# Gates carried with the gathered rows, and a rearranged tail, in a transformer block with 64 experts

## What was changed

The 64 gates of each token are stored behind its row h in DRAM, so a row is 1088 wide, and a gather brings them along. GpSimd picks the column of the block's expert into `gate_column`, and ScalarE's copy out of PSUM scales by it. The selection of gates by slot falls away. In the tail all eight tiles of h and shared rows are loaded and combined before the first sum, the expert rows are added with plain additions, all input products come ahead of the gate products and are kept in SBUF, and the last tile's gate part is done in two halves, its residual on the vector engine.

```diff
-            sp.wait_ge(down_done, n_routed + SHB)
-            sp.wait_ge(y_st, n_routed * 16 + SHB * 16)
...
+            for t in range(3):
+                sp.dma_start(pt_sb[t], p_t[t]).then_inc(pt_in[t], 16)
+            sp.wait_ge(dn_free, NE)
+            sp.wait_ge(y_st, SHB * 16)
+            for t in range(NT):
+                ts = slice(t * P, (t + 1) * P)
                 if t >= 2:
-                    sp.wait_ge(o_rdy, t - 1)
...
+                    sp.wait_ge(a_rdy, t - 1)
+                for dst, src in ((acc[t], h1_d[ts, 0:D]), (ysh[t % 2], y_d[ts, :])):
+                    sp.dma_start(dst, src).then_inc(row_in[t % 2], 16)
+            for t in range(3, NT):
+                sp.wait_ge(t_rdy, n_routed * 2 + (T_ALL + 2) + t - 2)
+                sp.dma_start(pt_sb[t % 3], p_t[t]).then_inc(pt_in[t % 3], 16)
...
+            def own_gates(i, gathered, r):
+
+                pool.wait_ge(x_got[i], gathered)
+                e1 = pool.value_load(tab[0:1, bass.ds(r + (SHB + 1), 1)], min_val=1, max_val=NE)
+                pool.tensor_copy(gcol[:, bass.ds(r + 3, 1)], xg[i][:, bass.ds(e1 + (D - 1), 1)]).then_inc(gcol_rdy, 1)
...
-                pool.wait_ge(t_rdy, r * 2 + (T_ALL + 4))
-                pool.sem_inc(go, 1)
                 with pool.If(odd < 1):
+                    own_gates(0, r * 8 + 16, r)
+                    pool.wait_ge(gcol_rdy, r + 3)
+                    pool.wait_ge(t_rdy, r * 2 + (T_ALL + 4))
+                    pool.sem_inc(go, 1)
                     gather(0, column, r + 4)
...
-                act.activation(y_sb, lg[1][:, :], ACT.Copy).then_inc(y_out, 1)
+                act.wait_ge(gcol_rdy, g - (SHB - 2))
+                act.activation(y_sb, lg[1][:, :], ACT.Copy, scale=gcol[:, bass.ds(g - (SHB - 2), 1)]).then_inc(y_out, 1)
...
+            for t in range(NT):
+                turn_out2(ppT)
+                act.wait_ge(p_mm, t + 1)
+                for c in range(2):
+                    act.activation(pp[:, t, c * 512:(c + 1) * 512], pa[c][:, :], ACT.Copy).then_inc(pp_rdy, 1)
...
             pe.wait_ge(ple_in, 16 * 5)
+            for t in range(NT):
+                pe.wait_ge(pt_in[t % 3], 16 * (t // 3 + 1))
+                turn2([pt_sb[t % 3][:, j * P:(j + 1) * P] for j in range(2)])
+                pe.wait_ge(t_out, base + tu[0])
+                if t:
+                    pe.wait_ge(pp_rdy, 2 * t)
+                for c in range(2):
+                    for k in range(2):
+                        m = pe.matmul(pa[c][:, :], ppT[:, k, :], wpp[:, k, c * 512:(c + 1) * 512],
+                                      start=(k == 0), stop=(k == 1))
+                m.then_inc(p_mm, 1)
             pe.wait_ge(y_out, n_routed + SHB)
...
-            gates_by_slot()
...
+            def last_half(c):
+
+                t, h = NT - 1, slice(512 * c, 512 * (c + 1))
+                if c == 0:
+                    dve.wait_ge(m_rdy, t)
+                    dve.wait_ge(g_half, 1)
+                    dve.tensor_tensor(zt[:, h], lg[t % 2][:, h], bp[:, h], ALU.add).then_inc(z_rdy, 1)
+                    dve.wait_ge(o_st[t % 2], 16 * (t // 2))
+                    dve.wait_ge(pp_rdy, 2 * NT)
+                else:
+                    dve.wait_ge(g_mm, t + 1)
+                    dve.tensor_tensor(zt[:, h], lg[t % 2][:, h], bp[:, h], ALU.add).then_inc(z_rdy, 1)
+                dve.wait_ge(s_rdy, t + 1 + c)
+                dve.tensor_tensor(ot[t % 2][:, h], zt[:, h], pp[:, t, h], ALU.mult).then_inc(m_rdy, 1)
+                dve.wait_ge(m_rdy, t + 1 + c)
+                dve.tensor_tensor(ot[t % 2][:, h], ot[t % 2][:, h], acc[t][:, h], ALU.add).then_inc(o_half, 1)
...
             for t in range(NT):
-                a = acc[t % 3]
-                dve.wait_ge(row_in[t % 3], 48 * (t // 3 + 1))
-                link(dve.scalar_tensor_tensor(a, a, ALPHA, ysh[t % 3], ALU.mult, ALU.add))
+                dve.wait_ge(row_in[t % 2], 32 * (t // 2 + 1))
+                dve.scalar_tensor_tensor(acc[t], acc[t], ALPHA, ysh[t % 2], ALU.mult, ALU.add).then_inc(a_rdy, 1)
+            dve.wait_ge(a_rdy, NT)
+            for t in range(NT):
+                a = acc[t]
                 for k in range(TOPK):
                     dve.wait_ge(y_in[k], 16 * (t + 1))
-                    dve.scalar_tensor_tensor(a, yk[k], gate8[:, t, k:k + 1], a, ALU.mult, ALU.add).then_inc(y_used, 1)
+                    dve.tensor_tensor(a, a, yk[k], ALU.add).then_inc(y_used, 1)
```

More of the change, by code:

```diff
@@ L58 @@
 IDXC = MAXB - SHB + 4
+RW = D + NE
 RING = 4
@@ L88, in build @@
     h_d = nc.dram_tensor("h_emb", (S, D), F32).ap()
-    h1_d = nc.dram_tensor("h_mix", (S, D), F32).ap()
+    h1_d = nc.dram_tensor("h_mix", (S, RW), F32).ap()
     y_d = nc.dram_tensor("y_slots", (MAXB * P, D), F32).ap()
@@ L149, in build @@
         xTh, xTl = at(38400, KC, P, dt=F32R, name="xT_hi"), at(42768, KC, P, dt=F32R, name="xT_lo")
-        xg = [at(o, D, name="rows") for o in (37376, 44304)]
+        xs = at(37376, D, name="shared_rows")
+        xg = [at(o, RW, name="rows") for o in (40704, 44304)]
         xT = at(38400, KC, P, name="xT")
         idx_all = at(39424, IDXC, dt=U32, name="idx_all")
-        idx_f, idx_pad = at(39560, P, name="idx_f"), at(39688, P, name="idx_pad")
+        idx_f, idx_pad = at(45880, P, name="idx_f"), at(46008, P, name="idx_pad")
         sg, hid, hidT = at(39936, ED), at(40192, ED), at(40448, 2, P)
@@ L161, in build @@
         slot8i = at(41928, NT, TOPK, dt=U32)
-        gate8 = at(41992, NT, TOPK)
         tab = at(42056, 2 * P, dt=I32)
@@ L183, in build @@
         sh_up_v, sh_dn_v = up_v(w_shu), dn_v(w_shd)
-        xg_v = [v.rearrange("p (q k) -> p k q", k=KC) for v in xg]
+        xs_v = xs.rearrange("p (q k) -> p k q", k=KC)
+        xg_v = [v[:, 0:D].rearrange("p (q k) -> p k q", k=KC) for v in xg]
+        gcol = at(39560, IDXC, name="gate_column")
         hid_v = hid.rearrange("p (q j) -> p j q", j=2)
@@ L187, in build @@
         g2, b2, bp = at(47184, D), at(48208, D), at(49232, D)
[L189 to L195, removed]
+        acc = [at(24576 + 1024 * t, D, name="acc") for t in range(NT)]
+        ysh = [at(34816 + 1024 * i, D, name="ysh") for i in range(2)]
+        yk = [at(o, D, name="yk") for o in (8192, 9216, 10240, 37376, 38400, 42768, 44304, 40704)]
+        pp = at(0, NT, D, name="input_rows")
+        h2T = at(22528, KC, P, name="h2T")
+        zt, ot = at(11264, D, name="gate_arg"), [at(32768 + 1024 * i, D, name="out_rows") for i in range(2)]
+        pt_sb = [at(23808 + 256 * i, PLE, name="layer_in") for i in range(3)]
+        ppT = at(23552, 2, P, name="layer_inT")
         ident = at(51200, P)
@@ L322, in build @@
         idx_own = sem("index_column")
+        gate_rdy = sem("gates_ready")
+        gate_st = sem("gates_stored")
+        gcol_rdy = sem("gate_column_ready")
         x_got = [sem(f"rows_gathered{i}") for i in range(2)]
@@ L334, in build @@
         ple_in = sem("ple_weights_in")
-        row_in = [sem(f"tile_in{i}") for i in range(3)]
-        y_in = [sem(f"y_in{i}") for i in range(TOPK)]
+        row_in = [sem(f"tile_in{i}") for i in range(2)]
+        pt_in = [sem(f"layer_input_in{i}") for i in range(3)]
+        a_rdy = sem("shared_part_ready")
+        y_in = [sem(f"y_in{k}") for k in range(TOPK)]
         y_used = sem("y_used")
@@ L341, in build @@
         m_rdy = sem("gated_ready")
+        pp_rdy = sem("input_rows_ready")
+        g_half = sem("gate_products_half")
+        o_half = sem("last_out_halves")
         z_rdy = sem("gate_argument")
@@ L536, in _ @@
                     sp.wait_ge(h1_rdy, t + 1)
-                    sp.dma_start(h1_d[t * P:(t + 1) * P, :], h1).then_inc(h1_st, 16)
+                    sp.dma_start(h1_d[t * P:(t + 1) * P, 0:D], h1).then_inc(h1_st, 16)
             sp.wait_ge(l_rdy, N_IDX + 2 * (NTK - 1))
@@ L547, in shared_rows @@
                     sp.wait_ge(t_rdy, turned_at["xT", b - 1])
-                sp.dma_start(xg[0], h1_d[b * P:(b + 1) * P, :]).then_inc(xs_got, 16)
+                sp.dma_start(xs, h1_d[b * P:(b + 1) * P, 0:D]).then_inc(xs_got, 16)
             def load_up(r, place):
@@ L564, in _ @@
             sp.wait_ge(h1_rdy, NT)
-            sp.dma_start(h1_d[(NT - 1) * P:S, :], h1).then_inc(h1_st, 16)
+            sp.dma_start(h1_d[(NT - 1) * P:S, 0:D], h1).then_inc(h1_st, 16)
             shared_rows(3)
@@ L572, in _ @@
                 shared_rows(b)
+                if b == 5:
+                    sp.wait_ge(gate_rdy, 1)
+                    sp.dma_start(h1_d[:, D:RW].rearrange("(t q) e -> q t e", q=P), gate).then_inc(gate_st, 16)
             sp.wait_ge(up_done, SHB)
@@ L595, in _ @@
             n_routed = sp.value_load(bend_i[0:1, NE:NE + 1], min_val=NE, max_val=MAXB - SHB)
-            sp.wait_ge(down_done, n_routed + SHB)
-            sp.wait_ge(y_st, n_routed * 16 + SHB * 16)
[L599 to L605, removed]
-                if t >= 2:
-                    sp.wait_ge(o_rdy, t - 1)
```

(89 more changed lines are left out.)

## The computation

```python
gate = jnp.take_along_axis(scores, eidx, axis=-1)
gate = gate / jnp.sum(gate, axis=-1, keepdims=True) * ROUTED_SCALE
...
xb = xt[toks]
hid = jax.nn.silu(xb @ w_exp_gate[e]) * (xb @ w_exp_up[e])
y = (hid @ w_exp_down[e]) * wts[:, None]
return acc.at[toks].add(y.astype(acc.dtype)), None
...
shared = (jax.nn.silu(xt @ w_sh_gate) * (xt @ w_sh_up)) @ w_sh_down
...
h = layer_norm(DEEPNORM_ALPHA * h + ffn, ln2_g[i], ln2_b[i])
gate = jax.nn.sigmoid(jnp.einsum('bsd,de->bse', h, w_ple_gate[i]) + b_ple_gate[i])
h = h + gate * jnp.einsum('bsk,kd->bsd', p[i], w_ple_proj[i])
```

## The kernel as it stood

| | before |
|---|---|
| median of 3 runs | 2354.12 us (2348.21 to 2358.11) |
| profiled execution | 2348.05 us, span 2346.4 us |
| PE busy | 2115.9 us (90%) |
| DVE busy | 1620.0 us (69%) |
| ACT busy | 932.0 us (40%) |
| POOL busy | 393.9 us (17%) |

### Its profile

One profiled execution on the slowest core, in us unless ns is written; L12 is line 12 of the kernel. 1 busy time (PEld: TensorE's weight loads), 2 busy tenths in 40 slices (PEclk: granted clock), 3 DMA queues, 4 the chain that ended last, 5 costly groups with the idle time before them and its releaser, 6 DMA issues.

```text
span 2346.4 us, 30877 instructions
## 1 busy us (share of the span) xinstructions
PE 2115.9 (90%) x9070; PEld 1458.0 (62%) x9071; DVE 1620.0 (69%) x2606; ACT 932.0 (40%) x1441; POOL 393.9 (17%) x421
## 2 busy tenths in 40 slices
PE   6978998897889999978889999999999999993987
PEld 4533444344566677744467888888888778883443
DVE  7588999897444555524677786667765777877995
ACT  2211112212233444421147675656655676761111
POOL 0000144441000000000011111111111111113662
PEclk9988999996777999988889999999999999996999
DMA  4201110004222221144259897878876888978772
GB/s 179 99 0 36 36 36 2 35 0 175 90 90 90 90 90 55 37 171 171 99 198 338 310 350 269 310 276 292 301 266 226 337 333 302 351 269 304 258 272 85
DMA packets 92382, 423.92 MB, mean 181 GB/s; under 512 B 17424, under 2 KB 18576, under 8 KB 66832
## 3 DMA queue, kind: packets, MB, share of 16 engines
q1 hardware_dynamic: 53856, 301.24, 35.0%
q0 software_dynamic: 23472, 67.14, 8.9%
q10 hardware_dynamic: 14976, 54.53, 5.7%
HBM read 374.10 MB, written 100.66 MB: 202 GB/s over the span
## 4 chain that ended last, share of the span: by engine, by line
PE 70%; DVE 20%; issue 4%; DMA 3%; ACT 2%; POOL 1%; POOLq 0%; SPq 0%; DVEq 0%; ACTq 0%
PE logit L1211 22%; PE logit L1223 11%; PE acc L982 9%; DVE at L1413 5%; PE logit L1159 5%; DVE at L1412 5%; PE turn L958 4%; PE turn L1108 4%; PE acc L1061 4%; DVE acc L1763 3%; PE logit L1038 3%; PE logit L1077 2%; PE logit L1013 2%; PE logit L1087 1%; DMA raw_up<-in_w_exp_up 1%
## 5 line engine op out<-in xcount | busy, mean ns | idle before, releaser
L982 PE MATMUL acc<-at,at 128*128 128x512 f32 (+1 forms) x1024 | 412.5, 559 | 0.0
L1569 DVE TENSOR_TENSOR lo_up<-raw_up,hi_up 128x1024 fp32r<-128x1024 f32 x256 | 296.5, 1221 | 95.5 <-ACT hi_up L804 95.4
L982 PEld LDWEIGHTS acc<-at,at 128*128 128x128 f32 x1024 | 184.8, 193 | 203.2 <-issue 203.2
L804 ACT ACTIVATE hi_up<-raw_up 128x1024 fp32r<-128x1024 f32 x256 | 249.9, 1048 | 46.7 <-ACT at L897 24.6
L755 ACT ACTIVATE at<-turn 128x512 f32<-128x512 f32 (+4 forms) x232 | 122.1, 534 | 289.1 <-PE turn L958 265.9
L1211 PE MATMUL logit<-hi_up,xT_hi 128*128 128x512 f32 x768 | 205.6, 410 | 19.1 <-issue 18.2
L1211 PE MATMUL logit<-hi_up,xT_lo 128*128 128x512 f32 x768 | 195.4, 397 | 0.0
L1211 PE MATMUL logit<-lo_up,xT_hi 128*128 128x512 f32 x768 | 191.4, 392 | 0.0
L679 POOL COPY at<-idx_all 128x1 uint32 (+1 forms) x99 | 44.6, 451 | 828.3 <-PE turn L1108 717.1
L958 PE MATMUL turn<-at,at 128*128 128x128 f32 x792 | 137.0, 300 | 50.3 <-DVE at L1320 17.9
L785 ACT ACTIVATE at<-acc 128x512 f32<-128x512 f32 x64 | 35.3, 551 | 356.0 <-PE acc L982 356.0
(11 more groups left out here) (223 smaller groups left out, 3426.5 us busy)
## 6 DMA issues: line engine op xcount, KB each, us to landing
raw_up<-in_w_exp_gate SPq DMA_DIRECT2D x64, 1024.0 KB, 9.0
raw_up<-in_w_exp_up SPq DMA_DIRECT2D x64, 1024.0 KB, 11.1
raw_dn<-in_w_exp_down SPq DMA_DIRECT2D x64, 1024.0 KB, 7.6
y_slots<-at ACTq DMA_DIRECT2D x104, 512.0 KB, 8.6
at<-in_w_in SPq DMA_DIRECT2D x7, 2048.0 KB, 7.7
at<-in_x SPq DMA_DIRECT2D x8, 512.0 KB, 8.5
h_emb<-at SPq DMA_DIRECT2D x8, 512.0 KB, 2.6
at<-in_w_o SPq DMA_DIRECT2D x1, 4096.0 KB, 12.9
```

The source lines that it names most:

```text
L804: act.activation(hi[:, h], raw_w[:, h], ACT.Copy).then_inc(hi_rdy, 1)
L982: m = pe.matmul(pa[u % 2][:, 0:n], hT[:, k, t * P:(t + 1) * P], w_sl[g % 2][:, k, 0:n], start=(k == 0), stop=(k == KC - 1))
L1569: dve.tensor_tensor(lo[:, h], raw_w[:, h], hi[:, h], ALU.subtract).then_inc(done, 1)
```

## On the chip

About level: a run takes 0.47% more time than it did.

The change made the kernel slower by half a per cent: 2364.54 us median (2356.29 to 2370.09, 14 runs) against 2353.62 us before, ratio 1.0047, 95% interval 1.0034 to 1.006. That is some 11 us. The time lies just above the predicted range, and the change went the other way.

What follows compares the result with a forecast made beforehand. The change was taken to act mostly behind the last routed block, where the vector engine sets the pace with TensorE close behind; -12 -5 +9 +5 = -3 us gave 2351 us, range 2340 to 2363.

Steps and rivals of the forecast that it cites:

- the step that said to expect nothing there: Expert loop: the scale rides on a copy that exists and GpSimd has idle time, so no change in time.
- That GpSimd has idle time for the gates: Expert loop: GpSimd can handle the gate column in idle time, so nothing is expected there.
- The tail's savings: Behind the last routed block: 12 us back over seven tiles and some 5 us from the last tile in halves.
- 12 us over seven tiles: Tail: no shared-row addition, cheaper gated additions and input product from SBUF save some 1.8 us of vector engine per tile.
- The end behind the last normalised tile: Last tile in halves: fewer matmuls, about half the gate arithmetic and no GpSimd residual save some 5 us.
- The tail's costs: Behind the last routed block: a first normalised tile 9 us later and some 5 us waiting for gate products.
- A later first tile: Start of tail: first sum waits for all eight tiles' loads, sharing DMA with first gathers; 9 us later, near 2176.
- the wait in tile 2 for late gate products: Tail: TensorE finishes input products first, near 2188, so the vector engine waits some 5 us in tile 2.
- The forecast's worst case: Tail: loads hold up gathers and input products run at lower clock, costing 30 us, 2367 us; slower overall given 0.11.

## Review

### Why the prediction was wrong

The forecast was 3 us faster, by a sum of -12 and -5 us in the tail against +9 and +5 us, and nothing in the expert loop. The kernel became 11 us slower.

**The main cause, with about half of the 11 us, is the expert loop, the step that said to expect nothing there.** It argued that the gate's scale rides on a copy that exists already. With a column of 128 gates as its scale, ScalarE's copy of 128x1024 out of PSUM takes 1117 ns instead of 1027, 97 times, and it starts some 0.1 us later behind the store that it waits for, as the column's address is worked out in between. The scaled copy alone, put into the kernel before, cost 5.9 us (ratio 1.0025, 1.0015 to 1.0035). Taken out of the kernel after, it gave back 5 us, and 4 us where the tail had been mended as well. The longer copies alone add up to 8.7 us, with the later start to some 18, an estimate, and about a third of that came through. ScalarE is not spare here: within each block the copy stands ahead of the rounding of the next expert's weights, and the vector engine's remainders wait for that rounding. With a plain copy that wait of the vector engine was 91.8, 92.4, 95.5 and 95.7 us in four kernels, with a scaled one 101.7, 104.0, 104.1 and 104.6 in the four others, whatever their gathers and tails. The last link, from the remainders to TensorE's next products, is argued from the kernel: TensorE's idle time ahead of them was 24.3 to 32.2 us with a plain copy and 31.4 to 33.3 with a scaled one. The Trainium skill, "ScalarE: Activation LUTs", section "What ACT_TABLE_LOAD costs", states that each [128,1] pointer operand adds about 93 ns to an activation; this trace agrees, with 90 ns.

**That GpSimd has idle time for the gates was right.** Without the picking the kernel took 2364.21 us, against 2364.54 with it.

**The tail's savings were sized well.** Forecast were 12 us over seven tiles: 149.3 us from the first to the last normalised tile became 145.5, with 9.07 us of a new wait in it, so 12.9 us were saved; with that wait gone (below) it was 136.2, 13.1 less than before. The end behind the last normalised tile fell from 30.4 to 24.8 us, 5.6 where 5 had been forecast.

**The tail's costs had the right mechanism and were too small.** A later first tile was put at 9 us and measured 12.1; the wait in tile 2 for late gate products was put at 5 us and measured 9.07. The first has a part that the forecast missed. The loads of h and shared rows now start before the last three routed results are stored, at 2132.8 us, with the DMA engines saturated (share 1.01 from 2125 to 2150). The store before the last holds ScalarE's last copy back until 3.2 us after the last product, and the last store takes longer (7.0 us against 2.6), so the first gather is issued 13.5 us after the last routed product instead of 5.8. That this late store does not decide the first sum is seen in the additions: they ran eight in a row, as soon as the eighth tile's loads were in and combined. Together the tail is 2.8 us longer, not 3 us shorter. The forecast's worst case, 2367 us, came near the measured time by another way: it had a late start that costs 30 us, and no loss in the loop.

**The wait in tile 2 comes from the order of requests.** With the input rows of tiles 3 to 7 loaded ahead of h and the shared rows, that wait was gone, the tail fell from 217.3 to 210.9 us, and the kernel was 5 us faster than the changed one. With that and the plain copy the time was back at the kernel before (ratio 1.0006, 0.9993 to 1.0019).

So of the 11 us the scaled copy holds 4 to 6 and the tail's balance 3. Of the 14 us between forecast and result the loop's copy accounts for 4 to 6 and the tail for 6. The rest, 2 to 4 us by this sum, is not settled, and may be more: with the plain copy and the early rows the tail was 5 us shorter than before and the time no shorter. Narrowing the gathered rows and leaving out the picking, with ScalarE's wait for the gate column, gave 4 us more, within overlapping intervals. That the first sum's wait for all eight tiles' loads makes tile 0 late was read from the trace; loads held back, or sums that wait for their own tile alone, were not tried.

### What to carry to other kernels

An operand added to an instruction that "is there anyway" has a price: multiply it by the count, look for what the queue must do ahead of it, and ask whether that engine, even at 40% busy over the span, stands in the chain of the loop. When work is moved ahead of a loop's consumers, list its loads in the order in which they are requested: what is needed first must not be requested last. Look also at the last stores, which the next stage waits for: beside bulk loads that started early they took longer here.

### What the runs showed of the hardware

A per-partition scale adds 90 ns to ScalarE's copy of 128x1024 from PSUM, and a scale column chosen at run time some 0.1 us more between the end of a wait and the copy. A 512 KB store, which landed 2.64 us after its issue at the end of the kernel before,

```profile
2133.05 2.64 DMA y_slots<-at
```

held the last copy back for 6.26 us after the change, when the loads of h and shared rows shared the DMA engines (ScalarE's timeline, with the idle time ahead of the copy):

```profile
2149.73 1.11 ACT L941 ACTIVATE at<-logit,gate_column 128x1024 f32<-128x1024 f32 x1 [6.26 <-DMA y_slots<-at]
```

In the loop before, beside the loads of weights, such stores took 8.7 us (median). The last two took 2.6 us each in both kernels with the old tail, and 3.6 to 7.0 in the five with the new one whose traces tell it. The Trainium skill, "DMA: Bandwidth & Descriptors", section "Queues, rings and completion order", states that each DMA engine takes turns between its queues packet by packet; the longer store agrees with that, and no run here shows the turns themselves.

The eight input products of a tile took 3.70 us in the six tiles that came 1.23 us behind the one before, and 5.92 and 5.90 us in the two behind TensorE's pauses of 5.14 and 9.95 us. In the two stretches in which these two tiles lie the granted clock was 0.84 and 0.83 of full speed, 2.4 GHz, and 1.00 in the next (us, then busy time and instructions of TensorE, its weight loads, the vector engine, ScalarE and GpSimd, granted clock, DMA share, GB/s):

```profile
2125.00:2150.00 25.00, 20.55 (x100) 16.81 (x98) 7.78 (x13) 5.44 (x9) 2.57 (x5) 0.99 1.01 383
2150.00:2175.00 25.00, 13.76 (x28) 5.71 (x28) 6.29 (x6) 5.04 (x10) 8.12 (x8) 0.84 0.95 348
2175.00:2200.00 25.00, 17.74 (x39) 7.71 (x40) 22.28 (x22) 4.47 (x10) 12.80 (x13) 0.83 0.78 272
2200.00:2225.00 25.00, 21.75 (x64) 10.34 (x63) 14.89 (x16) 6.01 (x11) 8.76 (x10) 1.00 0.63 227
```
